# Three output tiles moved to PSUM banks of their own, and six VectorE subtractions set between their sums

## The chip, the cores and the metric

One core of a Trainium2 chip runs the whole program. The metric is device time in microseconds. A run is one execution; times are medians over runs, and one further execution was profiled.

## The reference, cut to what matters

One layer of a streaming encoder, for 2048 prompt frames and 64 sample frames of width 1024, in fp32:

```
u, q, k, v = split(rms_norm(x) @ w_in)              # 256, 768, 192, 192 columns
pool_o = pool_mixer(u)                              # windowed means, 4 small maps
attn_o = band_attention(rms(q), rms(k), v)          # 12 heads of 64, 3 key heads, banded
h = x + concat(pool_o, attn_o) @ w_out              # 1024 x 1024
y = h + (silu(rms(h) @ w_gate) * (rms(h) @ w_up)) @ w_down
```

The outputs are y for both sets of frames and the last rows of u, k and v.

## The kernel before, in words

The frames are cut into 17 tiles of 128 (the last one, of the sample, has 64) and worked in three parts of 6, 6 and 5 tiles, called parts 0, 1 and 2. Each part goes through the input product, the attention, the product with `w_out` and the gated feed-forward. Every engine has its own program, written out by hand; the engines meet at counting semaphores, and each engine runs its list strictly in the order written. There is no planner.

fp32 products are made of three: an operand is split in a high part, rounded to the fast format, and a low part, what the rounding left. `split_products` (L793) issues high by high, high by low and low by high into one PSUM bank (L796, L797 and L798 in the profile). A tile of 64 rows is stored with its low part beside the high, and takes four matmuls in place of six per half (L968, L970, L973).

The product with `w_out` is summed in three groups over the 1024 inputs. Group 0 holds the pool's 256 channels, group 1 the first 256 head channels, group 2 the other 512, the mixed heads. A unit is one half (512 columns) of one tile in one group: six matmuls in groups 0 and 1 and twelve in group 2; for 64 rows four and eight. VectorE adds each unit's bank to `h` (L1669, and for 64 rows also L1667) and counts `d_free`. TensorE may overwrite a bank only when the sum that reads it is counted.

The attention (`attend`, one for each engine) runs over units n of one key head and one tile. For unit n TensorE transposes the probabilities to banks 6 and 7 (L919), then for unit n - 1 transposes the reciprocal denominators into bank 3 (L931) and multiplies the values into the same bank (L941). ScalarE copies the denominators to `r_sb` (L1399), and VectorE multiplies both into `o_sb` (L1856), counting `o_done`. Bank 3 is used again only after `o_done`. Banks 4 and 5 hold scores. From n = `out_at` on, each step also does one tile of groups 0 and 1 in banks 0 and 1 (`out_tile`).

Group 1 has three tiles left when the attention ends. Then:

- TensorE runs `weighted_values` for the last unit, in part 2 the transposes of the states to be stored (L847, L854, in banks 4 to 7), the three tiles of group 1 in banks 0 and 1, a wait on `split2` (four blocks of `w_out` split, their low parts by GpSimd), and then group 2 tile by tile in `order3`: tiles 0, 3, 1, 4, 2, 5 in parts 0 and 1, tiles 4, 0, 2, 1, 3 in part 2. Each tile of group 2 waits for its own low part, `mix_low`; those are counted in order of tile, so tile 4 of part 2 waits for all five.
- ScalarE rounds the high part of each tile's mixed heads (L1575) and, after tiles 1 and 3, that of a block of `w_out` (L1221).
- VectorE makes the low parts of the mixed heads, `mix_low_part` (L1876, with L1874 before it for the 64 rows), two tiles ahead of each tile's two sums (L2082).
- GpSimd makes the low parts of the four `w_out` blocks (`low_out`, L643); in part 2 all four come here, since it waits for the copied states first. Then it adds up weights (L676 to L679).

The last parts of group 2 overlap with the second norm and its transposes, after which the feed-forward loop begins.

Of the kernel before, what the change touches and what calls it, by code (L numbers as in the profile page):

```python
# [32 lines left out]
ALU = mybir.AluOpType  # L33
ACT = mybir.ActivationFunctionType
# [11 lines left out]
HD = 64  # L46
# [76 lines left out]
class Shape:  # L123
# [119 lines left out]
def build(nc, x_prompt, x_sample, cache_pool, cache_k, cache_v, norm_mix, w_in, w_pool, pool_scale,  # L243
# [4 lines left out]
    with ctx:  # L248
# [116 lines left out]
        tp_free = sem("tp_free")  # L365
# [424 lines left out]
        def _(pe):  # L790
            tp = [0]
# [131 lines left out]
            def weighted_values(s, n):  # L923

                g, t = s.units[n]
                ai, rows = s.a0 + n, s.rows[t]
                c0, c1 = s.keys(t)
                need(pe, o_done, ai)
                pe.wait_ge(rden_ready, ai + 1)
                for j in range(2):  # L930
                    nc.tensor.transpose(ps[:, 3, 256 + rows * j:256 + rows * (j + 1)],  # L931
                                        rden[0:rows, ai % 2, PART * j:PART * (j + 1)], ident[0:rows, 0:rows])
                pe.wait_ge(pt_done, ai + 1)
                for half in range(2):
                    a, b = max(c0, PART * half), min(c1, PART * (half + 1))
                    if a >= b:
                        continue
                    for e in range(2):
                        p = pt_sb[0:b - a, ai % 2, half, 0:GQA * rows]\
                            .rearrange("p (j e t) -> p e j t", e=2, j=2)  # L940
                        last = nc.tensor.matmul(ps[HD * e:HD * (e + 1), 3, 0:2 * rows],  # L941
                                                v_sb[0:b - a, s.slot(t) - 1 + half, HD * g:HD * (g + 1)],
                                                p[:, e], start=a == c0, stop=half == 1)
                last.then_inc(pv_ready, 1)
# [44 lines left out]
                need(pe, d_free, d0 + 2 * at + nh - 3)  # L989
                add_unit(s, s.bank(parity, at, nh), t, nh, *operands)  # L990

            def out_tile(s, j, t):

                if j == 1:
                    pe.wait_ge(group0_free, s.x0 // 2 + t + 1)
                for nh in range(2):
                    need(pe, d_free, s.d_unit(j, t, nh) - 1)
                    add_unit(s, nh, t, nh, *out_operands(j))

            def out_operands(j):  # L1000
# [142 lines left out]
            for s in shapes:  # L1143
# [24 lines left out]
                if s.has_sample:  # L1168
                    state_transposes(s)
                for n in range(s.nt - s.out1_early):  # L1170
                    out_tile(s, 1, s.out1_early + n)
                pe.wait_ge(split2, RING2 * s.p + 4)
                for at, t in enumerate(s.order3):
                    pe.wait_ge(mix_low, s.x0 // 2 + t + 1)
# [27 lines left out]
        def _(act):  # L1202
# [191 lines left out]
            def denominator_copy(s, n):  # L1394

                ai, rows = s.a0 + n, s.rows[s.units[n][1]]
                act.wait_ge(pv_ready, ai + 1)
                need(act, o_done, ai)
                nc.scalar.activation(r_sb[:, 0, 0:2 * rows], ps[:, 3, 256:256 + 2 * rows], ACT.Copy)\  # L1399
                    .then_inc(r_ready_t, 1)  # L1400

            def pool_high(s, b):
# [219 lines left out]
        def _(dve):  # L1622
# [227 lines left out]
            def outputs(s, n):  # L1850
                g, t = s.units[n]
                ai, rows = s.a0 + n, s.rows[t]
                dve.wait_ge(pv_ready, ai + 1)
                tok = slice(PART * t, PART * t + rows)
                dve.wait_ge(r_ready_t, ai + 1)
                nc.vector.tensor_tensor(o_sb[:, 2 * g:2 * g + 2, tok],  # L1856
                                        ps[:, 3, 0:2 * rows].rearrange("p (j t) -> p j t", j=2),
                                        r_sb[:, 0, 0:2 * rows].rearrange("p (j t) -> p j t", j=2), ALU.mult)\
                    .then_inc(o_done, 1)

            def out1_low(s):
# [175 lines left out]
            for s in shapes:  # L2037
# [35 lines left out]
                if s.has_sample:  # L2073
                    nc.vector.tensor_copy(k_st[0:DEC, 2 * KV_DIM:3 * KV_DIM], v_sb[0:DEC, s.slot(4), :])
                    for n, rows in enumerate((PART, DEC)):
# [6 lines left out]
                for n in range(s.nt - s.out1_early):  # L2082
                    for t in range(2 * n, min(2 * n + 2, s.nt)):
                        mix_low_part(s, t)
                    out_sums(s, 1, s.out1_early + n)
# [62 lines left out]
```

## Time and profile before

| | |
|---|---|
| median of 3 runs | 2240.54 us (2238.59 to 2243.63) |
| the profiled execution, its own time | 2238.25 us |
| its span in the trace | 2236.4 us |
| TensorE busy | 2135.8 us, 95% of the span |
| VectorE busy | 1327.4 us, 59% |
| ScalarE, GpSimd busy | 938.4 us and 940.2 us, 42% each |
| HBM traffic | 71 GB/s over the span |

The span is the time from the first to the last recorded instruction; the profiled execution's own time holds 1.85 us more around it. Times in the rows are microseconds from the start of the span.

### The profile page before, as it was taken

The numbers are of one execution on the slowest core, as the hardware profiler recorded it, in microseconds if no ns is written. First come the engines' busy times: TensorE is split into PE (matmuls) and PEld (weight loads), VectorE is DVE, ScalarE is ACT, GpSimd is POOL, SyncE is SP. The second block draws the span as 40 slices with busy tenths as digits, with TensorE's granted clock in tenths as the row PEclk, the third lists the DMA queues.
The fourth block names the chain that finished last, engine by engine and source line by source line (L and its number), as shares of the span: only waits on it lengthen the run. The fifth ranks groups of instructions, "written<-read, shape, count | busy, mean of one in ns | idle before, by whom it ended". The sixth has DMA issues, their size and how long they took to land.

```text
span 2236.4 us, 34415 instructions
## 1 busy us (share of the span) xinstructions
PE 2135.8 (95%) x11991; PEld 1900.1 (85%) x11991; DVE 1327.4 (59%) x2375; ACT 938.4 (42%) x2070; POOL 940.2 (42%) x626
## 2 busy tenths in 40 slices
PE   7999899999999999998999999999899889999998
PEld 6876789999999989766899999999887579899997
DVE  3558565545555445585656555554566866666675
ACT  4566353233232345763523233232467444343432
POOL 2411354445443414022644455444241347565663
PEclk9999999999999999999999999999999999999999
DMA  4101022122211233011221122211432113232321
GB/s 138 48 32 64 20 90 62 57 71 69 84 56 57 82 126 104 20 60 36 66 85 57 56 75 67 84 57 47 147 96 76 46 38 94 77 112 69 101 76 62
DMA packets 194387, 160.04 MB, mean 72 GB/s; under 512 B 7005, under 2 KB 176906, under 8 KB 194282
## 3 DMA queue, kind: packets, MB, share of 16 engines
q1 hardware_dynamic: 191326, 149.58, 22.0%
q10 hardware_dynamic: 2956, 9.08, 1.1%
q8 instruction: 64, 1.05, 0.2%
q14 instruction: 41, 0.34, 0.0%
HBM read 149.66 MB, written 9.07 MB: 71 GB/s over the span
## 4 chain that ended last, share of the span: by engine, by line
PE 80%; DVE 11%; ACT 6%; issue 2%; POOL 1%; DMA 1%; SPq 0%; DVEq 0%; ACTq 0%; POOLq 0%
PE ps L796 25%; PE ps L797 25%; PE ps L798 25%; DVE s_sb L1828 2%; DVE negmax L1833 2%; ACT s_sb L1372 2%; PE ps L810 1%; PE ps L903 1%; DVE h L1669 1%; PE ps L941 1%; DVE xt_lo L1876 1%; PE ps L919 1%; DVE kt_sb L1750 1%; ACT pt_sb L1389 1%; POOL ring_lo L643 1%
## 5 line engine op out<-in xcount | busy, mean ns | idle before, releaser
L643 POOL TENSOR_TENSOR ring_lo<-raw,ring_hi 128x512 fp32r<-128x512 f32 (+1 forms) x276 | 414.3, 1509 | 438.6 <-ACT ring_hi L1238 373.3
L1669 DVE TENSOR_TENSOR h<-ps,h 128x512 f32<-128x512 f32 (+1 forms) x476 | 322.0, 686 | 148.9 <-PE ps L798 145.1
L643 POOL TENSOR_TENSOR ring_lo<-st,ring_hi 128x512 fp32r<-128x512 f32 x198 | 265.7, 1349 | 305.3 <-ACT ring_hi L1238 304.7
L796 PE MATMUL ps<-xt_hi,ring_hi 128*128 128x384 f32 (+1 forms) x1152 | 380.2, 330 | 7.5 <-DVE h L1669 4.1
L797 PE MATMUL ps<-xt_lo,ring_hi 128*128 128x384 f32 (+1 forms) x1152 | 376.5, 327 | 0.0
L798 PE MATMUL ps<-xt_hi,ring_lo 128*128 128x384 f32 (+1 forms) x1152 | 376.0, 326 | 0.0
L643 POOL TENSOR_TENSOR w_lo<-raw,w_hi 128x1024 fp32r<-128x1024 f32 x66 | 159.4, 2417 | 318.6 <-ACT w_hi L1215 318.6
L796 PE MATMUL ps<-w_hi,act_hi 128*128 128x512 f32 x704 | 280.6, 399 | 8.7 <-DVE act_lo L1981 6.2
L797 PE MATMUL ps<-w_lo,act_hi 128*128 128x512 f32 x704 | 279.6, 397 | 0.0
L798 PE MATMUL ps<-w_hi,act_lo 128*128 128x512 f32 x704 | 279.5, 397 | 0.0
L1238 ACT ACTIVATE ring_hi<-st 128x512 fp32r<-128x512 f32 x198 | 124.7, 631 | 368.4 <-DVE st L1922 278.2
L796 PE MATMUL ps<-tx,ring_hi 128*128 128x384 f32 (+1 forms) x792 | 254.6, 321 | 1.3 <-DVE sg L1953 0.7
L797 PE MATMUL ps<-tx,ring_hi 128*128 128x384 f32 (+1 forms) x792 | 254.3, 321 | 0.0
L798 PE MATMUL ps<-tx,ring_lo 128*128 128x384 f32 (+1 forms) x792 | 254.3, 321 | 0.0
L1238 ACT ACTIVATE ring_hi<-raw 128x512 fp32r<-128x512 f32 x264 | 166.3, 630 | 168.4 <-PE ps L798 166.1
L796 PEld LDWEIGHTS ps<-xt_hi,ring_hi 128*128 128x128 f32 x1152 | 219.2, 190 | 14.2 <-DVE h L1669 4.5
L797 PEld LDWEIGHTS ps<-xt_lo,ring_hi 128*128 128x128 f32 x1152 | 219.0, 190 | 1.4
L798 PEld LDWEIGHTS ps<-xt_hi,ring_lo 128*128 128x128 f32 x1152 | 219.0, 190 | 0.0
L796 PEld LDWEIGHTS ps<-w_hi,act_hi 128*128 128x128 f32 x704 | 132.9, 189 | 40.8 <-issue 8.8
L1464 ACT ACTIVATE uu<-ps 128x384 f32<-128x384 f32 (+1 forms) x66 | 30.4, 461 | 317.7 <-PE ps L798 317.7
L798 PEld LDWEIGHTS ps<-w_hi,act_lo 128*128 128x128 f32 x704 | 133.0, 189 | 32.4
L797 PEld LDWEIGHTS ps<-w_lo,act_hi 128*128 128x128 f32 x704 | 133.0, 189 | 30.6
(205 smaller groups left out, 4032.9 us busy)
## 6 DMA issues: line engine op xcount, KB each, us to landing
raw<-in_w_gate SPq DMA_DIRECT2D x66, 512.0 KB, 5.2
raw<-in_w_up SPq DMA_DIRECT2D x66, 512.0 KB, 4.0
raw<-in_w_down SPq DMA_DIRECT2D x66, 512.0 KB, 3.3
raw<-in_w_in SPq DMA_DIRECT2D x33, 512.0 KB, 4.0
raw<-in_w_out SPq DMA_DIRECT2D x24, 512.0 KB, 4.3
h<-in_x_prompt SPq DMA_DIRECT2D x16, 512.0 KB, 7.9
out<-h ACTq DMA_DIRECT2D x16, 512.0 KB, 2.7
xload<-in_x_prompt SPq DMA_DIRECT2D x10, 512.0 KB, 5.8
```

Source lines behind the costliest of these rows:

```text
L643: nc.gpsimd.tensor_tensor(lo, raw, hi.bitcast(F32), ALU.subtract).then_inc(done, 1)
L796: nc.tensor.matmul(out, w_hi, m_hi, start=first, stop=False, skip_group_check=onto)
L797: nc.tensor.matmul(out, w_hi, m_lo, start=False, stop=False, skip_group_check=onto)
L798: return nc.tensor.matmul(out, w_lo, m_hi, start=False, stop=last, skip_group_check=onto)
L810: last = nc.tensor.transpose(bank[:, n * rows:(n + 1) * rows], src[0:rows, PART * c:PART * (c + 1)], ident[0:rows, 0:rows])
L903: last = nc.tensor.matmul(ps[0:rows, 4 + e, 256 * j + c0:256 * j + c1], qt_sb[HD * e:HD * (e + 1), g % 2, j, PART * t:PART * t + rows], kt ...
L1238: nc.scalar.activation(ring_hi[:, slot], left(which, p), ACT.Copy).then_inc(hi_done, 1)
L1372: nc.scalar.activation(p, p, ACT.Exp, bias=negmax[0:rows, ai % 2, hh:hh + 1], accum_out=den[0:rows, ai % 2, hh:hh + 1])
L1464: nc.scalar.activation(u2[:, 0:s.NB], ps[:, which if first else 4, 0:s.NB], ACT.Copy)\
L1669: nc.vector.tensor_tensor(out, ps[0:rows, bank, :], out, ALU.add).then_inc(d_free, 1)
L1828: last = nc.vector.scalar_tensor_tensor(s_sb[0:rows, b, hh, c0:c1], dist[0:rows, c0:c1], SLOPES[GQA * g + hh], ps[0:rows, 4 + e, 256 * j + ...
L1833: link(nc.vector.tensor_reduce(negmax[0:rows, b, :], s_sb[0:rows, b, :, c0:c1], AX.X, ALU.max, negate=True))
```

## The change

It does three things. The last unit's weighted values go to bank 2 instead of 3 (`pv_bank`), so that TensorE no longer waits there for `o_done` of the unit before; it waits for the last use of bank 2 instead (`ss_free`), and `r_sb` gets its two buffers used in turn. The three late tiles of group 1 go to banks 0 and 1, 4 and 5, 6 and 7 (`LATE_BANKS`); the second and third no longer wait for `d_free`, and before the second TensorE waits once for all readers of transposes in banks 4 to 7 (`tp_free`). On VectorE the low parts and the sums are put in a new order: low 0, low 1, both sums of the first late tile, low 2, first sum of the second, low 3, second sum of the second and both sums of the third, then low 4 and, where there is one, low 5.

```
@@ -102,6 +102,7 @@
 
 LATE = 2 * (len(SLABS) - EARLY)
 MEANS_AT = (5, 8)
+LATE_BANKS = (0, 4, 6)
 WHOLE = 7
 SLOPES = [float(np.float32(2.0) ** np.float32(-8.0 * (h + 1) / N_HEADS)) for h in range(N_HEADS)]
 EARLY_UNITS = [(m, nb) for m in range(2, EARLY) for nb in range(2)]
@@ -198,6 +199,10 @@
 
         d = n + 1 if n < 3 else n - self.nt + 6
         return d if d < 4 and n < 3 or 4 <= d < LATE else None
+
+    def pv_bank(self, n):
+
+        return 2 if n == len(self.units) - 1 else 3
 
     def dense_first(self, n):
 
@@ -925,10 +930,14 @@
                 g, t = s.units[n]
                 ai, rows = s.a0 + n, s.rows[t]
                 c0, c1 = s.keys(t)
-                need(pe, o_done, ai)
+                bank = s.pv_bank(n)
+                if bank == 2:
+                    pe.wait_ge(ss_free, s.o0 + 16)
+                else:
+                    need(pe, o_done, ai)
                 pe.wait_ge(rden_ready, ai + 1)
                 for j in range(2):
-                    nc.tensor.transpose(ps[:, 3, 256 + rows * j:256 + rows * (j + 1)],
+                    nc.tensor.transpose(ps[:, bank, 256 + rows * j:256 + rows * (j + 1)],
                                         rden[0:rows, ai % 2, PART * j:PART * (j + 1)], ident[0:rows, 0:rows])
                 pe.wait_ge(pt_done, ai + 1)
                 for half in range(2):
@@ -938,7 +947,7 @@
                     for e in range(2):
                         p = pt_sb[0:b - a, ai % 2, half, 0:GQA * rows]\
                             .rearrange("p (j e t) -> p e j t", e=2, j=2)
-                        last = nc.tensor.matmul(ps[HD * e:HD * (e + 1), 3, 0:2 * rows],
+                        last = nc.tensor.matmul(ps[HD * e:HD * (e + 1), bank, 0:2 * rows],
                                                 v_sb[0:b - a, s.slot(t) - 1 + half, HD * g:HD * (g + 1)],
                                                 p[:, e], start=a == c0, stop=half == 1)
                 last.then_inc(pv_ready, 1)
@@ -989,13 +998,14 @@
                 need(pe, d_free, d0 + 2 * at + nh - 3)
                 add_unit(s, s.bank(parity, at, nh), t, nh, *operands)
 
-            def out_tile(s, j, t):
+            def out_tile(s, j, t, base=0):
 
                 if j == 1:
                     pe.wait_ge(group0_free, s.x0 // 2 + t + 1)
                 for nh in range(2):
-                    need(pe, d_free, s.d_unit(j, t, nh) - 1)
-                    add_unit(s, nh, t, nh, *out_operands(j))
+                    if base == 0:
+                        need(pe, d_free, s.d_unit(j, t, nh) - 1)
+                    add_unit(s, base + nh, t, nh, *out_operands(j))
 
             def out_operands(j):
 
@@ -1168,7 +1178,9 @@
                 if s.has_sample:
                     state_transposes(s)
                 for n in range(s.nt - s.out1_early):
-                    out_tile(s, 1, s.out1_early + n)
+                    if n == 1:
+                        pe.wait_ge(tp_free, tp[0])
+                    out_tile(s, 1, s.out1_early + n, LATE_BANKS[n])
                 pe.wait_ge(split2, RING2 * s.p + 4)
                 for at, t in enumerate(s.order3):
                     pe.wait_ge(mix_low, s.x0 // 2 + t + 1)
@@ -1395,8 +1407,8 @@
 
                 ai, rows = s.a0 + n, s.rows[s.units[n][1]]
                 act.wait_ge(pv_ready, ai + 1)
-                need(act, o_done, ai)
-                nc.scalar.activation(r_sb[:, 0, 0:2 * rows], ps[:, 3, 256:256 + 2 * rows], ACT.Copy)\
+                need(act, o_done, ai - 1)
+                nc.scalar.activation(r_sb[:, ai % 2, 0:2 * rows], ps[:, s.pv_bank(n), 256:256 + 2 * rows], ACT.Copy)\
                     .then_inc(r_ready_t, 1)
 
             def pool_high(s, b):
@@ -1854,8 +1866,8 @@
                 tok = slice(PART * t, PART * t + rows)
                 dve.wait_ge(r_ready_t, ai + 1)
                 nc.vector.tensor_tensor(o_sb[:, 2 * g:2 * g + 2, tok],
-                                        ps[:, 3, 0:2 * rows].rearrange("p (j t) -> p j t", j=2),
-                                        r_sb[:, 0, 0:2 * rows].rearrange("p (j t) -> p j t", j=2), ALU.mult)\
+                                        ps[:, s.pv_bank(n), 0:2 * rows].rearrange("p (j t) -> p j t", j=2),
+                                        r_sb[:, ai % 2, 0:2 * rows].rearrange("p (j t) -> p j t", j=2), ALU.mult)\
                     .then_inc(o_done, 1)
 
             def out1_low(s):
@@ -2079,10 +2091,11 @@
                     bank = tp_wait()
                     nc.vector.tensor_copy(u_st[0:HIST, POOL_DIM:2 * POOL_DIM],
                                           bank[0:HIST, POOL_DIM:2 * POOL_DIM]).then_inc(tp_free, 1)
-                for n in range(s.nt - s.out1_early):
-                    for t in range(2 * n, min(2 * n + 2, s.nt)):
-                        mix_low_part(s, t)
-                    out_sums(s, 1, s.out1_early + n)
+                for t in range(s.nt):
+                    mix_low_part(s, t)
+                    for n, nh in {1: ((0, 0), (0, 1)), 2: ((1, 0),), 3: ((1, 1), (2, 0), (2, 1))}.get(t, ()):
+                        at = s.out1_early + n
+                        accumulate_unit(s, 1, LATE_BANKS[n] + nh, at, at, nh)
                 for at, t in enumerate(s.order3):
                     accumulate_unit(s, 2, s.bank(0, at, 0), at, t, 0)
                     if at >= 1:
```

## Rows read from the trace of the kernel before

**Rows 1.** the page, busy time and share of each engine

```profile
PE 2135.8 (95%) x11991; PEld 1900.1 (85%) x11991; DVE 1327.4 (59%) x2375; ACT 938.4 (42%) x2070; POOL 940.2 (42%) x626
```

**Rows 2.** the page, the chain that ended last, by engine

```profile
PE 80%; DVE 11%; ACT 6%; issue 2%; POOL 1%; DMA 1%; SPq 0%; DVEq 0%; ACTq 0%; POOLq 0%
```

**Rows 3.** the chain, 226 to 242 us, its shares by line

```profile
by line: DVE xt_lo L1876 28.1%; PE ps L796 17.3%; PE ps L797 14.5%; PE ps L798 14.5%; PE ps L941 9.2%; DVE h L1669 8.2%; PE ps L931 2.7%; DVE o_sb L1856 2.7%; ACT r_sb L1399 2.5%; issue 1.9%; DVEq L1855 0.1%
```

**Rows 4.** timeline, TensorE, part 0: start, us, line, operation, count [idle before <-releaser]

```profile
227.24 0.44 PE L931 MATMUL ps<-ident,rden 128*128 128x128 f32 x2 [1.01 <-DVE o_sb L1856]
228.63 0.50 PE L796 MATMUL ps<-w_hi,xt_hi 128*128 128x512 f32 x1
237.65 0.47 PE L796 MATMUL ps<-w_hi,xt_hi 128*128 128x512 f32 x1 [2.95 <-DVE h L1669]
240.50 0.40 PE L796 MATMUL ps<-ring_hi,xt_hi 128*128 128x512 f32 x1
257.31 1.03 PE L810 MATMUL ps<-ident,xp_sb 128*128 128x128 f32 x8
```

**Rows 5.** timeline, VectorE, part 0

```profile
227.10 1.28 DVE L1669 TENSOR_TENSOR h<-ps,h 128x512 f32<-128x512 f32 x2
229.68 1.30 DVE L1876 TENSOR_TENSOR xt_lo<-o_sb,xt_hi 128x512 fp32r<-128x512 f32 x2
232.33 4.58 DVE L1876 TENSOR_TENSOR xt_lo<-o_sb,xt_hi 128x512 fp32r<-128x512 f32 x2
236.83 1.27 DVE L1669 TENSOR_TENSOR h<-ps,h 128x512 f32<-128x512 f32 x2
```

**Rows 6.** timeline, ScalarE and GpSimd, part 0

```profile
230.06 1.05 ACT L1221 ACTIVATE w_out<-raw 128x1024 fp32r<-128x1024 f32 x1
231.19 5.16 POOL L643 TENSOR_TENSOR w_out<-raw,w_out 128x1024 fp32r<-128x1024 f32 x2 [11.98 <-ACT w_out L1221]
```

**Rows 7.** timeline, TensorE and VectorE, part 1

```profile
1016.26 0.50 PE L796 MATMUL ps<-w_hi,xt_hi 128*128 128x512 f32 x1
1025.30 0.76 PE L796 MATMUL ps<-w_hi,xt_hi 128*128 128x512 f32 x1 [2.94 <-DVE h L1669]
1029.50 0.40 PE L796 MATMUL ps<-ring_hi,xt_hi 128*128 128x512 f32 x1
1014.74 1.28 DVE L1669 TENSOR_TENSOR h<-ps,h 128x512 f32<-128x512 f32 x2
```

**Rows 8.** stretches: busy by engine, granted clock, DMA share, GB/s

```profile
1020.00:1030.00 10.00, 7.06 (x26) 5.41 (x25) 9.03 (x9) 1.78 (x3) 9.11 (x5) 0.83 0.37 107
```

**Rows 9.** timeline, TensorE, part 2

```profile
1768.10 0.48 PE L796 MATMUL ps<-w_hi,xt_hi 128*128 128x512 f32 x1
1773.54 0.47 PE L796 MATMUL ps<-w_hi,xt_hi 128*128 128x512 f32 x1 [2.44 <-DVE h L1669]
1779.11 0.69 PE L968 MATMUL ps<-w_hi,xt_hi 128*128 128x512 f32 x1 [2.57 <-DVE h L1669]
1782.58 0.42 PE L968 MATMUL ps<-ring_hi,xt_hi 128*128 128x512 f32 x1
```

**Rows 10.** timeline, VectorE, part 2

```profile
1769.31 3.48 DVE L1876 TENSOR_TENSOR xt_lo<-o_sb,xt_hi 128x512 fp32r<-128x512 f32 x2
1773.91 4.44 DVE L1876 TENSOR_TENSOR xt_lo<-o_sb,xt_hi 128x512 fp32r<-128x512 f32 x2
1779.48 1.38 DVE L1874 TENSOR_TENSOR xt_hi<-o_sb,xt_hi 128x256 fp32r<-128x256 f32 x1
1780.78 1.49 DVE L1876 TENSOR_TENSOR xt_lo<-o_sb,xt_hi 128x256 fp32r<-128x256 f32 x1
1782.31 0.69 DVE L1667 TENSOR_TENSOR h<-ps,h 64x512 f32<-64x512 f32 x1
```

**Rows 11.** timeline, part 2, one low part and the GpSimd subtraction beside it

```profile
1775.51 2.85 DVE L1876 TENSOR_TENSOR xt_lo<-o_sb,xt_hi 128x512 fp32r<-128x512 f32 x1
1775.00 2.81 POOL L643 TENSOR_TENSOR w_out<-raw,w_out 128x1024 fp32r<-128x1024 f32 x1
```

More of the change, by code:

```diff
@@ L104 @@
 MEANS_AT = (5, 8)
+LATE_BANKS = (0, 4, 6)
 WHOLE = 7
@@ L200, in late_unit, with pv_bank @@
         return d if d < 4 and n < 3 or 4 <= d < LATE else None
+    def pv_bank(self, n):
+        return 2 if n == len(self.units) - 1 else 3
     def dense_first(self, n):
@@ L927, in weighted_values @@
                 c0, c1 = s.keys(t)
-                need(pe, o_done, ai)
+                bank = s.pv_bank(n)
+                if bank == 2:
+                    pe.wait_ge(ss_free, s.o0 + 16)
+                else:
+                    need(pe, o_done, ai)
                 pe.wait_ge(rden_ready, ai + 1)
                 for j in range(2):
-                    nc.tensor.transpose(ps[:, 3, 256 + rows * j:256 + rows * (j + 1)],
+                    nc.tensor.transpose(ps[:, bank, 256 + rows * j:256 + rows * (j + 1)],
                                         rden[0:rows, ai % 2, PART * j:PART * (j + 1)], ident[0:rows, 0:rows])
@@ L940, in weighted_values @@
                             .rearrange("p (j e t) -> p e j t", e=2, j=2)
-                        last = nc.tensor.matmul(ps[HD * e:HD * (e + 1), 3, 0:2 * rows],
+                        last = nc.tensor.matmul(ps[HD * e:HD * (e + 1), bank, 0:2 * rows],
                                                 v_sb[0:b - a, s.slot(t) - 1 + half, HD * g:HD * (g + 1)],
@@ L990, in add_half, with out_tile @@
                 add_unit(s, s.bank(parity, at, nh), t, nh, *operands)
-            def out_tile(s, j, t):
+            def out_tile(s, j, t, base=0):
                 if j == 1:
@@ L996, in out_tile @@
                 for nh in range(2):
-                    need(pe, d_free, s.d_unit(j, t, nh) - 1)
-                    add_unit(s, nh, t, nh, *out_operands(j))
+                    if base == 0:
+                        need(pe, d_free, s.d_unit(j, t, nh) - 1)
+                    add_unit(s, base + nh, t, nh, *out_operands(j))
             def out_operands(j):
@@ L1170, in _ @@
                 for n in range(s.nt - s.out1_early):
-                    out_tile(s, 1, s.out1_early + n)
+                    if n == 1:
+                        pe.wait_ge(tp_free, tp[0])
+                    out_tile(s, 1, s.out1_early + n, LATE_BANKS[n])
                 pe.wait_ge(split2, RING2 * s.p + 4)
@@ L1397, in denominator_copy @@
                 act.wait_ge(pv_ready, ai + 1)
-                need(act, o_done, ai)
-                nc.scalar.activation(r_sb[:, 0, 0:2 * rows], ps[:, 3, 256:256 + 2 * rows], ACT.Copy)\
+                need(act, o_done, ai - 1)
+                nc.scalar.activation(r_sb[:, ai % 2, 0:2 * rows], ps[:, s.pv_bank(n), 256:256 + 2 * rows], ACT.Copy)\
                     .then_inc(r_ready_t, 1)
@@ L1856, in outputs @@
                 nc.vector.tensor_tensor(o_sb[:, 2 * g:2 * g + 2, tok],
-                                        ps[:, 3, 0:2 * rows].rearrange("p (j t) -> p j t", j=2),
-                                        r_sb[:, 0, 0:2 * rows].rearrange("p (j t) -> p j t", j=2), ALU.mult)\
+                                        ps[:, s.pv_bank(n), 0:2 * rows].rearrange("p (j t) -> p j t", j=2),
+                                        r_sb[:, ai % 2, 0:2 * rows].rearrange("p (j t) -> p j t", j=2), ALU.mult)\
                     .then_inc(o_done, 1)
@@ L2081, in _ @@
                                           bank[0:HIST, POOL_DIM:2 * POOL_DIM]).then_inc(tp_free, 1)
[L2082 to L2085, printed above, removed]
+                for t in range(s.nt):
+                    mix_low_part(s, t)
+                    for n, nh in {1: ((0, 0), (0, 1)), 2: ((1, 0),), 3: ((1, 1), (2, 0), (2, 1))}.get(t, ()):
+                        at = s.out1_early + n
+                        accumulate_unit(s, 1, LATE_BANKS[n] + nh, at, at, nh)
                 for at, t in enumerate(s.order3):
```

## The prediction

> **What bounds the kernel now.** I read the page's busy shares first: TensorE works 95% of the span, no other engine above 60% [rows 1]. Its idle time is 100 us in all, so a change of waits alone can only win a few of these. The page's chain agrees, 80% TensorE and 11% VectorE [rows 2]. Next I looked for the VectorE share at the place of the change: the chain from 226 to 242 us, the end of the attention in part 0, gives 28.1% to the low parts of the mixed heads (L1876) and 8.2% to the sums (L1669) [rows 3]. So here VectorE, not TensorE, sets the end. The timelines of the three parts then show which instruction is late.
>
> In part 0 TensorE waits 1.01 us for `o_done` before the last unit's values, and 2.95 us, before the third late tile, for a sum [rows 4]. That sum is late because two low parts stand ahead of it, 4.58 us for two, where the two before took 1.30 us [rows 5]. The difference is GpSimd, which subtracts from 231.19 to 236.35 [rows 6]. A single pair shows how: GpSimd's subtraction ends at 1775.00 + 2.81 = 1777.81, and the low part that began beside it, at 1775.51, ends at 1778.36, 0.55 us later [rows 11]. A low part waits out the GpSimd operation that runs and then takes its own 0.6 us. The sums, which read PSUM, keep 0.64 us each while GpSimd runs (half of 1.27 or 1.28 for two [rows 5]). Part 1 repeats part 0 with a wait of 2.94 us [rows 7]; part 2 waits twice, 2.44 and 2.57 us [rows 9].
>
> **The change, part by part.** No matmul, subtraction, sum or DMA is added or removed; only order, banks and waits change.
>
> *Last unit in bank 2.* The wait of 1.01 us goes in each part. What is late next: the first late tile needs the first of the two sums at 227.10, done at 227.74. TensorE follows a sum by 0.18 us (the sum that began at 236.83 was done at 237.47, TensorE began at 237.65), so the tile starts at 227.92 in place of 228.63, 0.7 us sooner [rows 4, 5]. The new wait, on `ss_free`, counts head sums read long before and costs nothing; `r_sb` in two buffers only takes a wait off ScalarE.
>
> *Late tiles in banks 4 to 7, part 0.* Three tiles of group 2, 24 matmuls each, run from 240.50 to 257.31, so twelve take 2.80 us; that is a late tile. Three without a gap end at 227.92 + 8.4 = 236.32, and group 2 starts there in place of 240.50: 4.18 us won [rows 4]. The wait added before the second tile, on `tp_free`, concerns transposes read before the attention began; its cost is nothing in parts 0 and 1. Queued behind it are only TensorE's tiles.
>
> Group 2 has two conditions of its own. `split2` needs GpSimd's fourth low part. It ended at 236.35, and it begins when ScalarE has rounded the third block, at 231.11 [rows 6]. ScalarE's work moves up with the last unit by the 1.01 us, so I expect 235.3; if nothing moves it is 236.35 and the tile starts 0.2 us late. `d_free` needs the first sum of the second late tile. By the new order it stands behind three low parts: low 0 and 1 as before but 0.7 to 0.9 sooner, two sums, low 2 behind GpSimd's first operation (231.19 - 1.1 + 2.4 + 0.55 = 233.0), then 0.64: 233.7, 2.6 us ahead of need. Low 3 follows at 236.0, wanted only by the second tile of group 2 at 236.3 + 5.6. So both are covered.
>
> *Part 1.* The same steps: 1014.74 + 0.64 + 0.18 + 8.4 = 1023.96 against 1029.50, 5.54 us won [rows 7]. It is 1.35 more than part 0 because the third tile ran at a lower clock there: 1029.50 - 1025.30 = 4.20 us against 240.50 - 237.65 = 2.85 [rows 4, 7], with the granted clock at 0.83 over 10 us, which is 3.4 us at half [rows 8].
>
> *Part 2* is the cost. Group 2 begins there with tile 4, which needs low 4. Before, low 4 stood ahead of the third late tile's sums; now it stands behind them, and behind both waits for TensorE. All else moves up by part of the 1.01 us (bounds 0 and 1.01; I take 0.7). VectorE from 1769.31 - 0.7 = 1768.61 on [rows 10]: low 0 and 1, 3.48, to 1772.1; two sums, 1.2, to 1773.3; low 2, 0.55 behind GpSimd's second operation (it ended where the third began, 1775.00 - 0.7, [rows 11]), to 1774.9; one sum to 1775.5; low 3, 0.55 behind the third (1777.81 - 0.7), to 1777.7; one sum to 1778.3; then the third tile's two 64-row units, four additions of 0.72 (1782.31 to 1785.19 is four such steps, the first row stands [rows 10]), to 1781.2. Low 4 is two operations. Uncovered by GpSimd they would take half of a low part's 0.65 each, 0.7 together; in the rows they took 2.79 (1779.48 to 1782.27); two waits for a whole operation of 1.7 plus 0.5 make 4.4. I take 2.6, near the rows, since GpSimd still adds weights at that time. Low 4 is done at 1783.8 and TensorE starts at 1784.0, against 1782.58 [rows 9]: 1.4 us lost, bounds 0.5 won and 3.2 lost. GpSimd's four low parts, which `split2` counts, end before that: the last begins at 1777.81 - 0.7 and takes some 2.8, to 1779.9 [rows 11].
>
> Meanwhile TensorE, its tiles no longer held, starts the first at about 1767.1, does 2.8 + 2.8 + 1.9 us of matmuls (eight of 0.233 for 64 rows) and stands idle from 1774.6 to 1784.0, 9.4 us in one piece where it had 2.44 and 2.57. No stretch of this length within a dense stage stands in the trace. After 2.95 us in part 0 the clock stayed up, after 2.94 in part 1 it was at half for 3.4 us [rows 4, 7, 8]; before, in part 2, the third tile's eight matmuls took 3.47 us in place of 1.9 [rows 9]. I take one stretch at half rate, 3.4 us filled with matmuls, which costs 1.7 us; bounds 0 (part 0) and two stretches, 3.4 us. Part 2 so loses 3.1 us, bounds 0.5 won and 6.6 lost.
>
> The Trainium skill ("TensorE: Matmul & The Clock Gate", Part 1) says that the throttled state is the default and that activity releases it. By that rule the long idle time ends at half rate for certain and the sum is as above; by part 0's row alone, where a wait left the clock up, part 2 would lose 1.4 us and the total would be 1.7 us better.
>
> Sum: -4.18 - 5.54 + 3.1 = -6.6 us. The profiled execution took 2238.25 us (span 2236.4 and 1.85 around it), so it becomes 2231.6. The median of the runs, 2240.54, stands 2.3 us above that execution; the same step from the median gives 2233.9, and I say 2234.
>
> Nothing later should give this back. The second norm, the weights and the loads start from sums of group 2 or from semaphores that TensorE's products release, and all of these move with it.
>
> **The rivals.**
>
> *GpSimd becomes the bound* (chance 0.13). `split2` had 240.50 - 236.35 = 4.15 us to spare in part 0 and keeps about 1. If VectorE's low parts, now spread out, hold up GpSimd's two operations by 0.55 us once more each, and ScalarE does not start them sooner, group 2 starts at 237.5 to 238: 1.5 us less won in parts 0 and 1 each, -3.6 us, 2236.9. For it: GpSimd's operations took 2.81 us beside a low part [rows 11]. Against: two of them took 5.16 us in the rows with two low parts beside them already [rows 6].
>
> *The gain is given back before the feed-forward* (0.10). If the second norm's chain through ScalarE, GpSimd and VectorE were set by something that does not move, parts 0 and 1 would win nothing and part 2 lose its 3.1: 2243.6; half of it gives 2238.8. Against: TensorE runs group 2 without a gap up to 257.31 [rows 4], so that chain starts from its sums.
>
> *The clock stays down in part 2* (0.05, the case on the other side). After 9.4 us idle TensorE may be granted half rate through much of group 2, whose matmuls take some 30 us at full rate. Each microsecond at half rate costs half of one. Parts 0 and 1 win 9.7, the late start costs 1.4, so from 16.6 us at half rate on the kernel is slower; 30 us of work at half rate cost 30, and the time would be 2262. Against: the rows show 3.4 us [rows 8].
>
> *The banks don't free the tiles* (0.02): if `tp_free` or a bank's reader still holds the second tile, the gain is the 0.7 us of each part less part 2's cost, 2241.5.
>
> **How the numbers follow.** The forecast has 0.70. Its own bounds are -10.2 (part 2 wins 0.5) and -3.1 (part 2 loses 6.6), 2230.3 to 2237.4. The runs shown spread 2 us to either side; with the rivals' 2236.9 and 2238.8 the range is 2229.5 to 2239. Under 0.2%, 4.5 us, a measurement of this kernel can't be told from no change. Of the forecast's 0.70 nine tenths lie beyond that, with a little from the first rival: faster 0.65. No difference takes the rest of the forecast, most of the first two rivals and the fourth, 0.29. Slower takes the clock rival and a little of the second, 0.06.
>
> **What would show it.** In parts 0 and 1 the new profile should have no wait of TensorE for L1669 between the late tiles, group 2 beginning within 8.6 us of the first late tile, and no half clock near 1025. In part 2 one idle piece of 8 to 11 us before L968, ended by L1876, and a granted clock below 1 right after it. It is wrong if group 2 of part 0 waits for GpSimd's L643, if the idle piece in part 2 is missing, or if the second norm's transposes (L810) wait longer than before.

## The result, and the profile after

The changed kernel took 2226.7 us (median of 6 runs, 2223.0 to 2230.4) against 2238.8 of the kernel before beside it: ratio 0.9943, interval 0.9931 to 0.9955. It is faster, as forecast, but by 12.1 us where the forecast said 6.6. Its profiled execution took 2227.8 us, with a span of 2226.0. Its lines are some ten further down: L796 to L798 are L801 to L803, L931 is L940, L968 is L977, L1669 is L1681, L1874 and L1876 are L1886 and L1888, L643 is L648.

The page gives busy time by engine, and then the chain by engine. Both stand where they stood [rows 1, 2]; a change of 0.5% doesn't show there:

```profile
PE 2131.7 (96%) x11991; PEld 1897.2 (85%) x11991; DVE 1323.2 (59%) x2375; ACT 937.7 (42%) x2070; POOL 939.6 (42%) x626
PE 80%; DVE 11%; ACT 6%; issue 2%; POOL 1%; DMA 1%; SPq 0%; DVEq 0%; ACTq 0%; POOLq 0%
```

**Part 0.** TensorE's timeline (start, duration, line, count, idle time before and its releaser):

```profile
224.82 0.38 PE L940 MATMUL ps<-ident,rden 128*128 128x128 f32 x2
226.14 0.44 PE L940 MATMUL ps<-ident,rden 128*128 128x128 f32 x2
227.91 0.47 PE L801 MATMUL ps<-w_hi,xt_hi 128*128 128x512 f32 x1 [0.32 <-DVE h L1681]
236.20 0.40 PE L801 MATMUL ps<-ring_hi,xt_hi 128*128 128x512 f32 x1
```

Beside [rows 4]: the wait of 1.01 us before the last unit is gone, and so is the 2.95 us inside the late tiles; group 2 begins at 236.20 where it began at 240.50, from the same start (224.84 before). VectorE and GpSimd in that stretch, beside [rows 5, 6]:

```profile
228.62 1.28 DVE L1888 TENSOR_TENSOR xt_lo<-o_sb,xt_hi 128x512 fp32r<-128x512 f32 x2
231.56 1.49 DVE L1888 TENSOR_TENSOR xt_lo<-o_sb,xt_hi 128x512 fp32r<-128x512 f32 x1
232.98 0.68 DVE L1681 TENSOR_TENSOR h<-ps,h 128x512 f32<-128x512 f32 x1
233.58 2.28 DVE L1888 TENSOR_TENSOR xt_lo<-o_sb,xt_hi 128x512 fp32r<-128x512 f32 x1
235.79 1.87 DVE L1681 TENSOR_TENSOR h<-ps,h 128x512 f32<-128x512 f32 x3
```
```profile
230.09 5.22 POOL L648 TENSOR_TENSOR w_out<-raw,w_out 128x1024 fp32r<-128x1024 f32 x2 [10.90 <-ACT w_out L1233]
```

Low 2 and low 3 still meet GpSimd: they take 1.49 and 2.28 us, where low 0 and 1 take 0.64 each. The sums that TensorE needs now stand between them and come in time.

**Part 1.** The same steps, and no half rate in the stretch that answers to [rows 8] (columns: stretch, busy time of PE, PEld, DVE, ACT and POOL, granted clock, DMA share, GB/s):

```profile
1012.78 0.47 PE L801 MATMUL ps<-w_hi,xt_hi 128*128 128x512 f32 x1 [0.32 <-DVE h L1681]
1021.06 0.40 PE L801 MATMUL ps<-ring_hi,xt_hi 128*128 128x512 f32 x1
```
```profile
1015.00:1025.00 10.00, 10.00 (x45) 8.20 (x44) 9.54 (x10) 2.91 (x5) 9.88 (x5) 1.00 0.36 106
1769.00:1779.00 10.00, 5.90 (x19) 4.11 (x20) 5.55 (x10) 0.00 (x0) 6.29 (x4) 0.66 0.37 105
```

The second of these stretches is part 2's: 0.66 over 10 us is 6.8 us at half rate (1.2 GHz), half of it while TensorE stood idle.

**Part 2.** TensorE, then VectorE and GpSimd, beside [rows 9 to 11]:

```profile
1764.13 0.39 PE L977 MATMUL ps<-w_hi,xt_hi 128*128 128x512 f32 x1
1773.10 0.77 PE L977 MATMUL ps<-ring_hi,xt_hi 128*128 128x512 f32 x1 [6.97 <-DVE xt_lo L1888]
1776.64 0.40 PE L977 MATMUL ps<-ring_hi,xt_hi 128*128 128x512 f32 x1
1778.49 0.39 PE L801 MATMUL ps<-ring_hi,xt_hi 128*128 128x512 f32 x1
```
```profile
1759.78 3.51 DVE L1888 TENSOR_TENSOR xt_lo<-o_sb,xt_hi 128x512 fp32r<-128x512 f32 x2
1771.65 0.68 DVE L1681 TENSOR_TENSOR h<-ps,h 64x512 f32<-64x512 f32 x1
1772.25 0.41 DVE L1886 TENSOR_TENSOR xt_hi<-o_sb,xt_hi 128x256 fp32r<-128x256 f32 x1
1772.59 0.41 DVE L1888 TENSOR_TENSOR xt_lo<-o_sb,xt_hi 128x256 fp32r<-128x256 f32 x1
```
```profile
1765.51 5.54 POOL L648 TENSOR_TENSOR w_out<-raw,w_out 128x1024 fp32r<-128x1024 f32 x2
1771.02 1.25 POOL L681 TENSOR_TENSOR st<-raw 128x512 f32<-128x512 f32 x1
1772.35 1.78 POOL L683 TENSOR_TENSOR st<-st,raw 128x512 f32<-128x512 f32 x1
```

The two waits are one, of 6.97 us, and the matmuls behind it run at half rate (0.77 us in place of 0.39). But low 4, the last two VectorE rows, took only 0.75 us from 1772.25 to 1773.00: it came in just as one GpSimd operation ended, at 1772.27.

Below, a stage is the time from the transposes of the last unit but one (L931, L940) to group 2's first matmul, on TensorE's timeline; in part 2 the time to group 2's second tile stands behind it. "Lost to half rate" is a run's span times one less its mean granted clock, and "at full clock" the rest of the span. This books half rate as lost also where TensorE stands idle or waits anyway, so it is more than half rate costs (e7 and e8 below show by how much). The clock is given to a thousandth, 2.2 us, so only means over many runs count. What stands behind ± is one standard error.

| | part 0 | part 1 | part 2 | run, us |
|---|---|---|---|---|
| before | 15.66 | 17.02 | 19.01 (22.75) | mean 2238.9 ± 0.3, 59 runs |
| changed | 11.38 | 11.38 | 17.98 (23.38) | mean 2226.6 ± 0.6, 11 runs |
| parts 0 and 1 alone | 11.36 | 11.38 | 18.81 (22.61) | median 2224.5 |
| part 2 alone | 16.91 | 15.66 | 17.99 (23.85) | median 2238.6 |
| banks alone | 11.80 | 11.79 | 17.72 (23.48) | median 2227.3 |
| order alone | 13.19 | 13.21 | 18.00 (23.35) | median 2226.0 |
| low 4 first | 11.38 | 11.36 | 17.72 (23.67) | median 2226.3 |

### The profile page after: what moved, and what is told of

It reads as the page before. It is cut to its first block, busy times and chain, and to the rows that moved or that the text cites. A ratio compares the mean times of both kernels' runs of the same rounds, so it can differ in the third digit from the quotient of the medians.

```text
span 2226.0 us, 34411 instructions
## 1 busy us (share of the span) xinstructions
PE 2131.7 (96%) x11991; PEld 1897.2 (85%) x11991; DVE 1323.2 (59%) x2375; ACT 937.7 (42%) x2070; POOL 939.6 (42%) x626
## 3 DMA queue, kind: packets, MB, share of 16 engines
q8 instruction: 64, 1.05, 0.2%
## 4 chain that ended last, share of the span: by engine, by line
PE 80%; DVE 11%; ACT 6%; issue 2%; POOL 1%; DMA 1%; SPq 0%; DVEq 0%; ACTq 0%; POOLq 0%
PE ps L801 25%; PE ps L803 25%; PE ps L802 25%; DVE s_sb L1840 2%; DVE negmax L1845 2%; ACT s_sb L1384 2%; DVE h L1681 1%; PE ps L908 1%; PE ps L815 1%; PE ps L950 1%; PE ps L924 1%; DVE kt_sb L1762 1%; DVE raw L1669 1%; ACT pt_sb L1401 1%; POOL ring_lo L648 1%
## 5 line engine op out<-in xcount | busy, mean ns | idle before, releaser
L648 POOL TENSOR_TENSOR ring_lo<-raw,ring_hi 128x512 fp32r<-128x512 f32 (+1 forms) x276 | 414.4, 1509 | 437.4 <-ACT ring_hi L1250 370.1
L1681 DVE TENSOR_TENSOR h<-ps,h 128x512 f32<-128x512 f32 (+1 forms) x476 | 322.0, 686 | 143.2 <-PE ps L803 139.7
L648 POOL TENSOR_TENSOR ring_lo<-st,ring_hi 128x512 fp32r<-128x512 f32 x198 | 265.6, 1349 | 304.5 <-ACT ring_hi L1250 303.9
L801 PE MATMUL ps<-xt_hi,ring_hi 128*128 128x384 f32 (+1 forms) x1152 | 378.0, 328 | 7.5 <-DVE h L1681 4.1
L803 PE MATMUL ps<-xt_hi,ring_lo 128*128 128x384 f32 (+1 forms) x1152 | 374.2, 325 | 0.0
L648 POOL TENSOR_TENSOR w_lo<-raw,w_hi 128x1024 fp32r<-128x1024 f32 x66 | 159.3, 2416 | 317.4 <-ACT w_hi L1227 317.4
L801 PE MATMUL ps<-w_hi,act_hi 128*128 128x512 f32 x704 | 281.2, 399 | 8.7 <-DVE act_lo L1993 6.2
L803 PE MATMUL ps<-w_hi,act_lo 128*128 128x512 f32 x704 | 280.3, 398 | 0.0
L801 PE MATMUL ps<-tx,ring_hi 128*128 128x384 f32 (+1 forms) x792 | 254.6, 321 | 1.5 <-DVE sg L1965 0.9
L803 PE MATMUL ps<-tx,ring_lo 128*128 128x384 f32 (+1 forms) x792 | 254.2, 321 | 0.0
L801 PEld LDWEIGHTS ps<-xt_hi,ring_hi 128*128 128x128 f32 x1152 | 217.3, 189 | 14.3 <-DVE h L1681 4.5
L803 PEld LDWEIGHTS ps<-xt_hi,ring_lo 128*128 128x128 f32 x1152 | 217.1, 188 | 0.0
L801 PEld LDWEIGHTS ps<-w_hi,act_hi 128*128 128x128 f32 x704 | 133.2, 189 | 40.9 <-issue 8.8
L803 PEld LDWEIGHTS ps<-w_hi,act_lo 128*128 128x128 f32 x704 | 133.3, 189 | 32.6
```

Source lines behind the costliest of these rows:

```text
L648: nc.gpsimd.tensor_tensor(lo, raw, hi.bitcast(F32), ALU.subtract).then_inc(done, 1)
L801: nc.tensor.matmul(out, w_hi, m_hi, start=first, stop=False, skip_group_check=onto)
L803: return nc.tensor.matmul(out, w_lo, m_hi, start=False, stop=last, skip_group_check=onto)
L1681: nc.vector.tensor_tensor(out, ps[0:rows, bank, :], out, ALU.add).then_inc(d_free, 1)
```

## The experiments

**The changed kernel again (e5), with no edit.** 

> The changed kernel once more, for the split of its gain into removed waits and clock (time = span x mean granted clock, plus what the half-rate stretches cost, plus 1.85 us). Theory W (waits alone): 12 us under before, of which 9 in span x clock and the rest chance; the cost of half rate is that of the kernel before, 23 to 24 us, within 1.5. Theory C: the half-rate cost is 2 us or more below that of before.

It took 2226.2 us, ratio 0.9947 (0.9934 to 0.9961). All 59 runs of before that stand beside the experiments average 2238.9 us, of which 24.3 are lost to half rate; the 11 of the changed kernel, these five and the first six, average 2226.6, with 20.8 lost. So of 12.3 ± 0.7 us, 8.8 ± 0.4 are won at full clock and 3.5 ± 0.9 by less half rate: Theory C, though most of the gain is waits.

**The parts apart (e1, e2).** The old or the new code, chosen in `pv_bank`, the late tiles and VectorE's order:

```
-        return 2 if n == len(self.units) - 1 else 3
+        return 2 if not self.has_sample and n == len(self.units) - 1 else 3   # e2: self.has_sample
```

Parts 0 and 1 alone (e1): 

> The change in parts 0 and 1 only; part 2 keeps the old banks and the old order. Theory W (removed waits): the gain is TensorE's removed idle time, 4.1 us in part 0 and 4.1 in part 1 by the two traces, and part 2 of the changed kernel wins and loses nothing, so this kernel is as fast as the changed one, 8 to 12 us under the kernel before (ratio 0.995). Theory P (the forecast's part 2 cost): part 2's long idle piece costs 3.1 us, so this kernel is some 3 us faster than the changed one, 13 to 15 us under before. Theory C (clock): a third or so of the gain comes from half-rate stretches that part 2's two old waits set off; with these waits back the gain falls to 7 us.

Part 2 alone (e2): 

> The change in part 2 only; parts 0 and 1 as before. Theory W: within 1 us of the kernel before. Theory P: 3 us slower. Theory C: 2 to 4 us faster, since the waits of 2.44 and 2.57 us with their half-rate stretch go and one stretch comes.

Parts 0 and 1 alone: ratio 0.9940 (0.9927 to 0.9954). Part 2 alone: 1.0000 (0.9991 to 1.0009), 11 runs. The gain is parts 0 and 1. Part 2, forecast at 3.1 us lost, loses less: nothing by e2 (0.3 ± 0.7 us faster than all runs of before), 1.7 ± 0.9 by e1, which keeps the old part 2 and is that much faster than the changed kernel. The stage's 0.63 lies between. Its wait in e2 is that of the changed kernel:

```profile
1783.22 0.76 PE L977 MATMUL ps<-ring_hi,xt_hi 128*128 128x512 f32 x1 [6.99 <-DVE xt_lo L1891]
```

**Banks alone, order alone, last unit alone (e3, e4, e11).** e3 keeps the new banks and puts VectorE's old order back; e4 keeps the new order and leaves all late tiles in banks 0 and 1; e11 does both, so that only the last unit's bank 2 is new. All three have that bank.

```
-LATE_BANKS = (0, 4, 6)
+LATE_BANKS = (0, 0, 0)          # e4, e11
```

Banks alone: 

> All new banks, but VectorE's old order: two low parts ahead of each tile's two sums. Theory 1, the banks are what matters: TensorE runs its three tiles without a wait, and group 2 starts when the first sum of the second tile is done behind low 0 to 3, at about 236.8 in part 0 against 236.2 with the new order; so 0.6 us less won in parts 0 and 1 each, 10 to 11 us under before. Theory 2, the order is what matters: less than half of the gain, under 5 us.

Order alone: 

> The new order on VectorE and the last unit in bank 2, but the three late tiles in banks 0 and 1 again, each waiting for the sum that frees its bank. The third tile then waits for one low part less: 1.0 us from bank 2 and about 2.3 us from the order in parts 0 and 1 each, and in part 2 low 4 comes behind the third tile's sums, 1 to 3 us lost. Theory 1 (banks matter): 3 to 5 us under before, less than half of the change's gain. Theory 2 (order matters): 8 to 12 us under.

Last unit alone: 

> Only the last unit in bank 2 and r_sb in two buffers; the late tiles in banks 0 and 1, VectorE's order as before. The end of the attention comes 1.0 us sooner, and with it the low parts and GpSimd's subtractions, so group 2 starts 1.0 us sooner in each part: 3 us faster. If TensorE's wait is only moved to the third tile's bank: no change.

Ratios 0.9945 (0.9932 to 0.9959), 0.9951 (0.9937 to 0.9965) and 0.9983 (0.9973 to 0.9993). On means e11 wins 3.9 ± 0.8 us (3 were expected), e4 7.9 ± 1.5 more and e3 8.2 ± 1.0 more, where both together win 8.4 ± 0.9 more. Either half does nearly all of the work without the other, and the second adds little: with banks of their own the tiles need no sum, and group 2 waits 0.28 us (first row, e3); with the sums sooner the third tile waits 1.09 in place of 2.95 (second row, e4). In e11 the wait of 2.94 is back (third row):

```profile
234.96 0.47 PE L801 MATMUL ps<-ring_hi,xt_hi 128*128 128x512 f32 x1 [0.28 <-DVE h L1681]
```
```profile
233.61 0.50 PE L801 MATMUL ps<-w_hi,xt_hi 128*128 128x512 f32 x1 [1.09 <-DVE h L1681]
```
```profile
235.86 0.77 PE L801 MATMUL ps<-w_hi,xt_hi 128*128 128x512 f32 x1 [2.94 <-DVE h L1681]
240.16 0.40 PE L801 MATMUL ps<-ring_hi,xt_hi 128*128 128x512 f32 x1
```

In e11 part 0's matmul behind the wait ran at half rate (0.77), where in [rows 4] it did not (0.47). By its stages e4 should be 3.6 us behind the changed kernel; its runs, 2225.0 to 2232.0, average 0.5 ± 1.4 behind. At full clock they are 3.5 ± 1.1 behind, as the stages say, but they lose 3.0 ± 2.3 less to half rate, and five runs don't tell whether that is chance.

**Low 4 first (e6).** In part 2, low 4 goes ahead of the third late tile's sums:

```
-for n, nh in {1: ((0, 0), (0, 1)), 2: ((1, 0),), 3: ((1, 1), (2, 0), (2, 1))}.get(t, ()):
+for n, nh in {1: ((0, 0), (0, 1)), 2: ((1, 0),), 3: ((1, 1),), 4: ((2, 0), (2, 1))}.get(t, ()):   # part 2
```

> The changed kernel with, in part 2 alone, low 4 ahead of the third late tile's two sums. By plain durations (the forecast's way): the four additions of 0.72 us go from in front of group 2, so part 2 is 2.9 us faster. By the port (a low part waits for the GpSimd operation that runs): low 4 would begin at 1769.4 instead of 1772.25, where GpSimd's fourth subtraction and the next one run until 1771.0 and 1772.3; its two operations end 0.3 to 0.5 us behind these, at about 1772.7, so nearly nothing is won: 0.2 to 0.5 us.

Group 2 began 0.26 us sooner, not the 2.9 that four additions take. VectorE and GpSimd in e6:

```profile
1766.52 1.96 DVE L1886 TENSOR_TENSOR xt_hi<-o_sb,xt_hi 128x256 fp32r<-128x256 f32 x1
1768.40 1.48 DVE L1888 TENSOR_TENSOR xt_lo<-o_sb,xt_hi 128x256 fp32r<-128x256 f32 x1
```
```profile
1762.66 5.54 POOL L648 TENSOR_TENSOR w_out<-raw,w_out 128x1024 fp32r<-128x1024 f32 x2
1768.16 1.45 POOL L681 TENSOR_TENSOR st<-raw 128x512 f32<-128x512 f32 x1
```

GpSimd's operations end at 1768.20 and 1769.61; the two halves of low 4 end at 1768.48 and 1769.88, each 0.27 to 0.28 later. So low 4, begun earlier, only waits longer, and its place in the order hardly matters. The run shows no difference from the changed kernel (2226.3).

**The clock in the waits (e7, e8).** Idle matmuls, whose products nobody reads, fill the bank waits of the kernel before (e7) and the long wait of part 2 in the changed kernel (e8):

```
+if n == 2 or n == 1 and s.has_sample:                      # e7, before the late tile n
+    fill(s, 2, 0, 8 if s.has_sample else 11)
+if s.has_sample: pe.wait_ge(o_done, s.a0 + len(s.units)); fill(s, 2, 0, 28)   # e8, before group 2
```

Before, filled: 

> The kernel before with idle matmuls (results never read, in bank 2) in its waits for a late tile's bank: 11 in parts 0 and 1 ahead of the third tile, 8 ahead of the second and third in part 2. All waits stay as they were; only TensorE is kept busy in them. Theory W: same time as before within 1 us. Theory C: the half-rate stretches that these waits set off go, 2 to 4 us faster, all of it in the cost of half rate.

Changed, filled: 

> The changed kernel with 28 idle matmuls (never read, bank 2) in part 2's idle piece of 6.97 us ahead of group 2. If the half-rate stretch there is set off by the idle piece: it goes, 1.3 to 1.9 us faster than the changed kernel, which would be the fastest so far. If not: no change, or 0.3 us slower where the matmuls run late.

The filled kernel before took 2235.6, ratio 0.9986 (0.9977 to 0.9996, 11 runs); on means 3.1 ± 0.8 us less. So the waits of [rows 4, 7, 9] have a second price, through the clock (Theory C). Part 1's stage is 1.35 us shorter (15.67) and part 0's as long as before (15.67). Part 2's is only 0.13 shorter (18.88): its third tile, which took 3.47 us at half rate [rows 9], is done sooner, but group 2 then waits for low 4. That is 1.5 us in these two profiles; the rest of the 3.1 has no place in a stage. The granted clock in the three stretches of e7, one of before in part 2, and group 2's first matmul in e7 ("issue": the profile shows no releaser):

```profile
230.00:240.00 10.00, 9.49 (x42) 7.50 (x42) 8.53 (x8) 1.03 (x2) 8.41 (x5) 1.00 0.36 105
1020.00:1030.00 10.00, 9.49 (x42) 7.48 (x41) 7.02 (x8) 0.00 (x0) 6.21 (x4) 1.00 0.33 97
1770.00:1780.00 10.00, 7.35 (x31) 5.12 (x30) 9.97 (x10) 0.39 (x2) 9.92 (x5) 1.00 0.67 192
```
```profile
1776.00:1786.00 10.00, 7.43 (x26) 4.70 (x25) 9.80 (x11) 0.00 (x0) 8.60 (x5) 0.83 0.55 157
1779.80 0.47 PE L968 MATMUL ps<-ring_hi,xt_hi 128*128 128x512 f32 x1 [1.20 <-issue]
```

The loss as booked fell by 5.8 ± 0.8 us, nearly twice the 3.1 that the time fell by.

In e8 the stretch of half rate in part 2 went too (1.00 from 1765 to 1775), and the mean fell by 0.7 ± 1.05 us (booked: 3.5 ± 1.3), where 1.7 was there to win. Its profile shows what took most of that: low 4 no longer slipped in. Its second operation waited for GpSimd, all of it took 1.82 us, and group 2 began 19.11 us behind the stage's start in place of 17.98, the second tile 22.90 in place of 23.38. VectorE, GpSimd and TensorE in e8:

```profile
1769.53 0.41 DVE L1895 TENSOR_TENSOR xt_hi<-o_sb,xt_hi 128x256 fp32r<-128x256 f32 x1
1769.87 1.48 DVE L1897 TENSOR_TENSOR xt_lo<-o_sb,xt_hi 128x256 fp32r<-128x256 f32 x1
1768.35 1.28 POOL L681 TENSOR_TENSOR st<-raw 128x512 f32<-128x512 f32 x1
1769.71 1.35 POOL L683 TENSOR_TENSOR st<-st,raw 128x512 f32<-128x512 f32 x1
1771.45 0.47 PE L977 MATMUL ps<-ring_hi,xt_hi 128*128 128x512 f32 x1 [1.76 <-issue]
```

Here GpSimd's L681 ended 0.10 us after low 4 began, in the changed kernel 0.02. All four profiles with part 2's wait filled (e8, e9, e12, e13) have low 4 at 1.8 us; those of the changed kernel, e2, e4 and e5 have it at 0.75. The two outcomes lie less than 0.1 us apart.

**All of it filled (e9, e10, e13).** Beside part 2's wait, idle matmuls ahead of the second norm's transposes; on the changed kernel (e9, and again as e13) and, with the bank waits filled as well, on the kernel before (e10):

```
+if at == 3 and blocks == T_BLOCKS:
+    norm2_transposes(s, i, T_BLOCKS[0:3])
+    pe.wait_ge(d_free, s.d_unit(2, 0) + 2 * at - 1)
+    fill(s.bank(0, at + 1, 0), 8, out_hi[1][:, 0:PART], out_hi[1][:, 0:512])
+    blocks = T_BLOCKS[3:4]
...
+fill(3, 30 if s.has_sample else 20, xt_hi[:, 0, 0:PART], xt_hi[:, 1, 0:s.NB])
```

e9: 

> The changed kernel with idle matmuls (never read) in its long TensorE waits of this stage: 28 in part 2 ahead of group 2, and in every part 8 ahead of the last combined transposes of the first pair (a wait of 2.1 us) and 20 or 30 ahead of those of the third (3.6 and 4.1 us). If these waits set off half-rate stretches as the waits for banks did: 4 to 7 us faster than the changed kernel, all of it in the cost of half rate, and the fastest kernel of all. If not: the same within 1 us, or slower where the matmuls run late.

e10: 

> The kernel before with the same idle matmuls, and with those of the experiment on its waits for a late tile's bank. With the clock held up in both kernels the difference to the changed kernel with its waits filled is that of the waits alone: 4.3 + 4.3 won and 0.6 lost, 8.0 us, if the rest of the gain (12.1 in all) is clock in these places. If the difference stays at 11 us or more, the rest is something else.

e13: 

> The changed kernel with its waits filled, once more, as the mate of the kernel with the delay: 2219 us as before within 1, some 7 us under the changed kernel. If its small spread of 0.3 us was chance, single runs spread 2 us to either side.

e9 took 2219.4 us, ratio 0.9912 (0.9896 to 0.9929), e13 2219.0, 0.9909 (0.9889 to 0.9928): 7 us better than the change alone, the best version here. (e13's runs spread from 2214.6 to 2220.7, so the narrow spread of e9 was chance.) e10 took 2230.9, 0.9959 (0.9944 to 0.9974). The filled pair still differs by 11.0 ± 0.8 us on means, the outcome that was to say "the rest is something else" than half rate behind these waits. Of it 9.1 ± 0.7 are at full clock and 1.8 ± 1.0 in the half rate that is left (11.1 and 9.3). By the stages e9 wins 4.29 us in part 0 and 4.35 in part 1, and loses 0.24 in part 2, where low 4 waits: 8.4. The other 2.6 I could not place: the two profiles differ by 2.5 at the boundary from part 1 to part 2, where e10 alone has half rate, but one profile each is no mean.

**A delay put in (e12).** e9 with eight more idle matmuls, 1.8 us, ahead of group 2 in part 0:

```
+if s.p == 0: pe.wait_ge(o_done, s.a0 + len(s.units)); fill(2, 8, w1_hi[:, 0, 0:PART], w1_hi[:, 1, 0:512])
```

> The changed kernel with its waits filled, and 8 more idle matmuls (never read) in part 0 ahead of group 2, where TensorE does not wait: they only delay all that follows, by 8 x 0.228 = 1.8 us. If what half rate costs in the rest of the kernel does not depend on when that rest runs: 1.8 us slower than the kernel without them. If it does depend on the moment: another step, between 1 us faster and 5 us slower, in the cost of half rate.

2222.1 us, ratio 0.9921 (0.9904 to 0.9939); 3.1 ± 0.7 above e9 and e13 on means. That is 1.3 more than the delay, at less than twice its uncertainty, and the loss to half rate is the same (8.4 in both): it doesn't settle whether a microsecond in such a stage costs more than one in the whole, but no extra cost of half rate shows.

## Why the prediction was right or wrong

**Last unit, banks, parts 0 and 1: right, to 0.1 us in this pair of profiles.** The stages fell by 4.28 and 5.64 where 4.18 and 5.54 were forecast. Each step came where it was put: first late tile 227.91 (227.92), low 2 done 233.05 (233.0), the sum that group 2 needs 233.66 (233.7), GpSimd done 235.31 (235.3), low 3 done 235.86 (236.0), group 2 at 236.20 (236.32). The half rate near 1025 is gone. That the profile of before has it in part 1 and not in part 0 is chance of the execution, as e2's and e11's profiles show (see below).

**"Part 2 is the cost": this step failed by its size.** Its term for low 4 was too large. +3.1 us was forecast; the stage to the second tile shows +0.63, e2's runs -0.3 ± 0.7 and e1's +1.7 ± 0.9. Moved to the clock of before (the stage starts 8.45 us sooner in the new profile), low 4 began at 1780.70, forecast 1781.2, and ended at 1781.45, forecast 1783.8; TensorE began at 1781.55, against 1784.0 forecast and 1782.58 before. The term of 2.6 us for low 4 measured 0.75. I had priced it from the row in which it waited twice for GpSimd [rows 10]; in the new order it slipped between two GpSimd operations, and the second of those was the longer one this time (1.78 us, where L683 took 1.34 in e6). The bound that I had for the uncovered case, 0.7, is what happened, but by luck of less than 0.1 us: in e8 the same two operations took 1.82. e6 shows why the later place cost next to nothing: an earlier low 4 only waits for the same operation. The other part of the term was right: 1.7 us for the half rate was forecast, and group 2's first tile took 5.40 us (23.38 - 17.98) in place of 3.74 (22.75 - 19.01), 1.66 more, behind an idle time of 6.97 us where I had 9.4.

The Trainium skill ("SBUF — State Buffer", Who interferes with whom) says that a VectorE operation with two SBUF inputs contends with a GpSimd operation that reads SBUF, and that the one issued second blocks until the first is done. The rows agree: in e6 the low part came second and ended 0.27 us behind GpSimd, in the changed kernel low 4's first operation came first and GpSimd's L683 grew. That low 4's second operation, begun 0.24 us behind L683's start, was not held (0.41 us), and the one in e8, begun 0.16 behind it, was (1.48), the rows don't explain.

**The clock elsewhere: put at nothing, and this step failed too.** I took one stretch of half rate out, in part 1, put one into part 2, and thought no other would change. In the stages the two do cancel. Booked as for the runs, the stretches of before lose 1.7 us in part 1 (0.17 x 10 [rows 8]) and 1.7 in part 2 (0.83, shown with e7), that of the changed kernel 3.4 in part 2 (0.34 x 10). But the runs lose 3.5 ± 0.9 us less to half rate, so that lies outside the stages, where the forecast has no term. The whole account: forecast -6.6; stages -4.28 - 5.64 + 0.63 = -9.3; runs -12.3 ± 0.7. At full clock the stages' 9.3 and the runs' 8.8 ± 0.4 nearly agree, so the last 3.0 us are, by this booking, half rate elsewhere. As the booking counts too much (5.8 for 3.1 us in e7), a third of them may be something else. Behind which of the other waits it sits, and why there is less of it, stays open: that differs between executions of one kernel. Of three kernels that keep the third tile's old wait, the profile of before shows half rate behind it in part 1 alone, e2's in part 0 alone and e11's in both. What half rate added to the matmuls behind the old waits, 1.35 us in part 1 and 1.57 in part 2 (3.47 - 1.9), comes near e7's 3.1, but that is chance: the 1.57 was covered by the wait for low 4.

**The base.** The median of the three runs that I started from, 2240.5, lay 1.6 us above the later mean of 2238.9. Of the 7.3 us between 2234.0 and 2226.7 so 3.0 lie outside the stages, 2.5 are part 2, 1.6 are the base, and 0.2 parts 0 and 1. Part 2's 0.63 lay inside its own bounds; without the 3.0 the time would have come out inside the range.

**The rivals.** GpSimd was not the bound: it ended at 235.31, group 2 began at 236.20. Up to the second norm nothing was given back: its first transposes (L815) came at 253.01, 16.81 us behind group 2's start, as before (257.31 - 240.50). From there to its last ones, though, the changed kernel's profile takes 37.28 us in part 0 and 37.30 in part 1, where before took 35.74 in each (293.05 - 257.31), and 31.24 in part 2 in place of 32.46. So in this pair of profiles 1.9 us of the gain go again before the feed-forward, and not by a chain that doesn't move, as the rival had it, but by half rate (the last section shows the stretch). It is no fixed price of the change: e6 and e8 take 35.8 us there in part 0, e1 and e4 in part 1.

```profile
253.01 1.03 PE L815 MATMUL ps<-ident,xp_sb 128*128 128x128 f32 x8
293.05 2.44 PE L810 MATMUL ps<-ident,raw 128*128 128x128 f32 x16 [3.60 <-DVE raw L1730]
```

The clock did not stay down in part 2: one stretch, then 1.00 from 1779 to 1789. The banks freed the tiles: no wait between them in any part.

## What to carry to other kernels

A wait of 2 to 4 us on TensorE has two prices, its length and the half rate that may follow; read span at full clock and loss to half rate apart, as means over runs, before a gain is explained by one profile. Low parts that take both inputs from SBUF ended here 0.27 to 0.55 us behind the GpSimd operation that ran beside them, while sums that read PSUM kept their 0.64 us, so put the sums that are waited for between them. Price such a low part by where it meets GpSimd's operations, at both ends, not by one row: low 4 took 0.75, 1.82, 2.79 and 3.36 us in the changed kernel, e8, before and e6. Two cures for the same wait did not add up here, so try each alone first. Where TensorE must wait, matmuls that nobody reads can keep the clock up: 7 us of 2227 here.

## What the runs showed of the hardware that I had not expected

The length of a wait did not tell whether half rate followed. In the changed kernel's profile it follows a wait of 2.08 us (first two rows: the wait, and the stretch with 0.83), and does not follow one of 3.59 (next two). Before, the same instruction waits the same 2.08 us, and the clock stays at 1.00 (last two):

```profile
263.47 0.63 PE L815 MATMUL ps<-ident,raw 128*128 128x128 f32 x4 [2.08 <-DVE xt_lo L1729]
258.00:268.00 10.00, 7.92 (x39) 6.50 (x38) 5.01 (x8) 4.19 (x9) 0.00 (x0) 0.83 0.00 1
290.29 1.97 PE L815 MATMUL ps<-ident,raw 128*128 128x128 f32 x16 [3.59 <-DVE raw L1742]
289.00:299.00 10.00, 8.71 (x56) 8.71 (x57) 5.89 (x10) 5.51 (x9) 3.89 (x4) 1.00 0.30 107
267.77 0.63 PE L810 MATMUL ps<-ident,raw 128*128 128x128 f32 x4 [2.08 <-DVE xt_lo L1717]
240.50:275.00 34.50, 32.42 (x160) 26.59 (x159) 17.07 (x23) 10.35 (x24) 7.92 (x7) 1.00 0.00 1
```
